# The first feed-forward in three products of high and low parts, its modulation units on TensorE's column groups

### What is the reference?

```python
def conv_ffn(h, w_up, conv_w, conv_b, w_down):        # first block; h: 256 x 1024
    u = depthwise_conv(h @ w_up, conv_w) + conv_b      # w_up: 1024 x 5632, three taps
    gate, val = jnp.split(u, 2, axis=-1)
    return (jax.nn.silu(gate) * val) @ w_down          # w_down: 2816 x 1024
...
cs = jax.nn.silu(c)
for l in range(2):                                     # second part
    mod = cs @ ada_w[l] + ada_b[l]                     # 1024 x 6144 for each l
...
```

### What was edited?

The list of split feed-forwards gets `ffn1` as a second member, and one wait takes another semaphore.

```diff
@@ -316,7 +316,7 @@
         w_hi = [(hi_a, hi_b)[i // 3][:, i % 3, :] for i in range(NHI)]
-        SPLIT = ('ffn2',)
+        SPLIT = ('ffn1', 'ffn2')
 
@@ -1806,7 +1806,7 @@
                     bank = A.full(act, ("ffn1", "gu", f))
                     if f >= 3:
-                        act.wait_ge(gT_ready, f - 2)
+                        act.wait_ge(hid_full, f - 2)
```

### Where does the old version spend its time?

How to read it: one execution, slowest core, us unless ns; L and a number is a source line. 1 busy time by engine, 2 the same in 40 slices (tenths; PEclk the granted TensorE clock), 3 DMA queues, 4 the chain that set the end, 5 groups by cost and what they waited for, 6 DMA issues and landing times.

```text
span 2272.7 us, 32238 instructions
## 1 busy us (share of the span) xinstructions
PE 2131.7 (94%) x13028; PEld 1794.5 (79%) x13028; DVE 1329.9 (59%) x2171; ACT 979.9 (43%) x1431; POOL 47.5 (2%) x73
## 2 busy tenths in 40 slices
PE   7899798889999899899999988999999999999998
PEld 5645787788888787799998767878888878788887
DVE  0332156325554412478860234889898989888896
ACT  2222423212111212343421223767686867677774
POOL 0000022110000000000000000000000000000000
PEclk8999699999999799899999987999999999999998
DMA  9421012238777542258893021999898989899993
GB/s 285 136 75 56 19 58 76 95 112 274 257 235 235 167 148 93 67 195 293 292 302 118 13 77 51 345 317 349 306 358 310 371 293 380 284 365 316 327 346 116
DMA packets 313731, 483.66 MB, mean 213 GB/s; under 512 B 14461, under 2 KB 202318, under 8 KB 313294
## 3 DMA queue, kind: packets, MB, share of 16 engines
q1 hardware_dynamic: 309920, 478.53, 61.5%
q10 hardware_dynamic: 3630, 2.67, 0.4%
HBM read 480.10 MB, written 1.05 MB: 212 GB/s over the span
## 4 chain that ended last, share of the span: by engine, by line
PE 89%; DVE 6%; ACT 3%; issue 1%; DMA 0%; SPq 0%; DVEq 0%; ACTq 0%
PE bank L686 15%; PE bank L1307 11%; PE bank L1309 11%; PE bank L1308 11%; PE bank L1122 7%; PE bank L1143 3%; PE bank L1199 2%; PE bank L665 2%; PE bank L950 2%; PE bank L1078 2%; PE bank L1081 2%; PE bank L1085 2%; PE bank L734 1%; PE bank L593 1%; PE bank L1329 1%
## 5 line engine op out<-in xcount | busy, mean ns | idle before, releaser
L2514 DVE TENSOR_TENSOR ring_parts<-ring,ring_parts 128x1024 fp32r<-128x1024 f32 x480 | 583.5, 1224 | 94.6 <-ACT ring_parts L1896 57.7
L1896 ACT ACTIVATE ring_parts<-ring 128x1024 fp32r<-128x1024 f32 x480 | 509.0, 1062 | 185.2 <-PE bank L1309 184.7
L686 PE MATMUL bank<-arena,ring 128*128 128x256 f32 (+1 forms) x1360 | 343.4, 411 | 7.0 <-ACT arena L1565 3.2
L686 PEld LDWEIGHTS bank<-arena,ring 128*128 128x128 f32 x1360 | 260.8, 194 | 78.6 <-issue 42.7
L1307 PE MATMUL bank<-ring_parts,xg_parts 128*128 128x512 f32 (+1 forms) x768 | 297.4, 387 | 24.0 <-DVE ring_parts L2514 15.4
L1309 PE MATMUL bank<-ring_parts,xg_parts 128*128 128x512 f32 (+1 forms) x768 | 290.5, 378 | 0.0
L1308 PE MATMUL bank<-ring_parts,xg_parts 128*128 128x512 f32 (+1 forms) x768 | 290.3, 378 | 0.0
L1307 PEld LDWEIGHTS bank<-ring_parts,xg_parts 128*128 128x128 f32 x768 | 147.7, 192 | 52.1 <-issue 24.1
L1309 PEld LDWEIGHTS bank<-ring_parts,xg_parts 128*128 128x128 f32 x768 | 147.4, 192 | 26.7
L1308 PEld LDWEIGHTS bank<-ring_parts,xg_parts 128*128 128x128 f32 x768 | 147.8, 192 | 25.3
L1122 PE MATMUL bank<-arena,ring 128*128 128x256 f32 x704 | 159.1, 385 | 1.2 <-ACT arena L1565 1.2
(11 more groups left out here) (354 smaller groups left out, 3314.5 us busy)
## 6 DMA issues: line engine op xcount, KB each, us to landing
ring<-in_moe_w_up_dram SPq DMA_DIRECT2D x176, 512.0 KB, 5.8
ring<-in_moe_w_gate_dram SPq DMA_DIRECT2D x152, 512.0 KB, 5.5
ring<-in_moe_w_down_dram SPq DMA_DIRECT2D x152, 512.0 KB, 5.5
ring<-in_ada_w_dram SPq DMA_DIRECT2D x48, 1024.0 KB, 5.3
ring<-in_w_in_dram SPq DMA_DIRECT2D x39, 1024.0 KB, 5.7
ring<-in_w_mod_dram SPq DMA_DIRECT2D x24, 1024.0 KB, 5.4
ring<-in_w_up_dram SPq DMA_DIRECT2D x22, 1024.0 KB, 5.2
ring<-in_w_out_dram SPq DMA_DIRECT2D x12, 1024.0 KB, 5.3
```

The source lines that it names most:

```text
L686: ins = mm(bank[:, 0:width], w[:, k, j * P:(j + 1) * P], h[:, k, 0:width], start=k == 0, stop=k == KT - 1)
L1896: F(wH[n % AHEAD], raw[n % HALVES], ACT.Copy).then_inc(wh_ready, 1)
L2514: V.tensor_tensor(wL[n % AHEAD], raw[n % HALVES], wH[n % AHEAD], ALU.subtract).then_inc(wl_ready, 1)
```

### How long did it take before?

| | us |
|---|---|
| median of 3 runs | 2268.1 (2266.5 to 2268.22) |
| the profiled execution | 2274.51 |
| its span in the trace | 2272.7 |
| PE busy | 2131.7 (94%) |
| DVE busy | 1329.9 (59%) |
| ACT busy | 979.9 (43%) |

### Faster or slower?

New time over old: 0.9906, so faster.

| | before | after |
|---|---|---|
| median | 2268.1 us (2264.2 to 2268.42, 5 executions) | 2246.49 us (2240.74 to 2251.83, 5 executions) |
| ratio | | 0.9906, 95% interval 0.9886 to 0.9927 |
| the profiled execution, its span | 2274.51, 2272.7 | 2243.01, 2241.2 |
| stage: first up product to first residual operation | 518.06 to 764.29, 246.2 us | 508.85 to 739.66, 230.8 us |
| rest of the span | 2026.5 us | 2010.4 us |

The two profiled executions lie 31.5 us apart, more than the medians, so a part of what the traces show belongs to these executions and not to the change.

The account below looks back on a forecast made before the run. TensorE was taken to bound the first feed-forward (busy 243.2 of 246 us). 40.6 us saved on products, less 24 for units and 3 for end and weights, gave 13.6; another 1 off for banks: 2255.5 us, range 2249 to 2263.

Parts of the forecast that it names:

- The products: First feed-forward: 528 products of 256 columns fall from 0.437 to 0.36 us each when split in three, 40.6 us less.
- The modulation units on TensorE: First feed-forward: 24 units move from VectorE onto TensorE at 1.0 us each, 24 us more; summing products unchanged.
- the serial end: End of the first feed-forward: row products, copy, sum, then residual run one behind the other, about 2 us more.
- The step that failed: First feed-forward: gain reckoned from regular products and units, with no term for a wait at the old kernel's end.
- Costs that were expected: First feed-forward: about 2 us for the serial end, 1 us for early weights, 1 us for late bank releases.
- the first weights: Ahead of the norm before the first feed-forward: splitting the early weights late costs about 1 us.
- PSUM banks that VectorE would release late: Short, up-only steps of 7.1 us on TensorE: bank releases late by a few tenths, 1 us off the gain.
- VectorE and ScalarE kept up: First feed-forward: VectorE about 6.5 us and ScalarE about 5.4 us per step, against TensorE's 20 us per pair of steps.
- The four terms: First feed-forward: products 40.6 us less, units 24 us more, old end wait not counted, serial end, weights and banks 2, 1, 1.

Follow-up runs that it names:

- only the order changed: Kernel before, with the last 16 down products of the first feed-forward put ahead of the summing products of modulation unit 22: 2262.96 us, ratio 0.9976.
- those of the second: The changed kernel again, no edit, in one job with 17 executions of the kernel before (median 2265.5 us): 2248.8 us, ratio 0.9918.

### Why was the prediction right in direction and wrong in size?

The main cause of the measured gain is the split: TensorE bounds the first feed-forward, and 16 products of 256 columns take 5.85 us in three fp32r parts where they took 6.99 us in fp32. That is 1.14 us in each of 33 groups of 16, 37.5 us. The 24 modulation units (vectors of a later block, which VectorE summed beside TensorE before) now run on TensorE and take 25.7 us of it back. A wait at the end of the old feed-forward went as well, with a slow clock behind it, 4.4 us. The whole stage, from the first up product to the residual, went from 246.2 to 230.8 us, and was 230.7 us when the same kernel was run again. The forecast was 12.6 us less in all, to 2255.5 us, with a range from 2249 to 2263; the measured time was 2246.49.

**The products.** The prediction took 0.437 - 0.36 = 0.077 us for each of 528 products, 40.6 us. The measured 37.5 us are 3 less. It had set unlike places side by side: 16 fp32 products right behind a summing product (6.99 us) and 16 split ones right behind other wide products (5.76). Behind a sum or a unit the first products start late, in either kind. Like with like it is 6.99 against 5.86 there and 6.90 against 5.76 elsewhere (together 13.89 and 11.62 us for 32 products), 1.13 or 1.14 us a group. Right in kind, slightly too large.

**The modulation units on TensorE.** The prediction took 24 x 1.0 us from the one place where such a unit already ran. Measured: 1.00 us for the eight products and 0.07 more for the summing ones, 25.7 us. With only the units moved and the products left in fp32 the stage took 269.1 us, 22.9 more than before; 25.7 and 1.0 for the serial end, less the 4.4 us of the old wait, make 22.3. The units hide behind nothing. The Trainium skill, "TensorE: Matmul & The Clock Gate", section "Packing small matmuls — row/col tiling", says that products of few output partitions placed in different column groups run at the same time. The traces agree: eight products of 32 output partitions and 256 columns take 1.00 us, where eight full-width ones would take 8 x 0.437 = 3.5 us.

**The step that failed: a wait of the old kernel was left out of the sum.** The prediction built the old stage from its regular steps and compared regular step with regular step. It put at nothing what its end had beside them: in the last steps TensorE stood 2.76 us for VectorE's sum of a modulation unit, and behind the pause the granted clock was 0.50 for 3 us, in a stretch from 755.9 to 758.9, and 1.00 again from 759.3 on, so that the next 16 products took 8.67 us and not 6.99. Together 4.4 us, and the new kernel has neither, since VectorE sums no units there. With only the order changed at this place, and all else as before, the stage took 241.9 us, and the mean of 12 executions was 5 us under that of before (the median 2.5). The trace of before had it: TensorE's idle time ahead of the summing products is 6.2 us over both feed-forwards, and 2.8 of it is this one wait. The Trainium skill, "TensorE: Matmul & The Clock Gate", section "The HAM clock gate (the "warmup" mystery)", has TensorE at 1.2 GHz after an idle stretch; the trace agrees, with a granted clock of 0.50 behind the pause.

**Costs that were expected and mostly did not come.** The prediction took off 2 us for the serial end (the last modulation unit's products, copy and sum, one behind the other), 1 us for the first weights, split ahead of the norm, 1 us for PSUM banks that VectorE would release late. Measured: two waits of 0.50 us at the end; the residual's last step was 1 us later after TensorE's projection but stayed hidden under the sum of squares (6.01 us from its first matmul to the first up product in both traces); and no wait for a bank: the list of TensorE's waits in the stage has 2.2 us, 1.2 of it at the start, as before, and 1.0 the two waits at the end. So VectorE and ScalarE kept up, as the prediction said, with 127 and 107 us of work in 231.

Put together from the measured terms: 37.5 - 25.7 + 4.4 - 1.0 = 15.2 us, and the stage shows 15.4. The four terms were off by 3.1, 1.7, 4.4 and 3.0 us, and the errors partly cancelled: the sum missed the stage by 2.8.

**The norm behind the stage.** From the first residual operation to the next projection 21.0 us before and 19.2 after: the first sum of squares took 6.75 us before and 4.98 (5.06 when run again) after, and the granted clock over this stretch was 0.54 before and 0.59 after. With the order alone changed the sum took 5.50, with the units alone moved 5.76, with the split alone 5.25. This 1.8 us was not in the prediction at all; with one trace of the kernel before, whether it belongs to the change or to that execution is not shown.

**The rest, and the range.** Put right by the stage alone, the forecast is 2268.1 - 15.4 = 2252.7 us, and with the norm 2250.9, both inside the range. So the wait that was left out made the size wrong, and what carried the time below the range is not in the stage: stage and norm make 17.2 us, the medians of the first comparison 21.6, those of the second 2265.5 - 2248.8 = 16.7. All 22 timed executions of before have a mean of 2266.7 us and a standard deviation of 4.0, all 11 of the changed kernel 2246.9 and 4.1: 19.8 us apart, with about 3 us either way. The prediction had three executions of before, within 2 us of each other (2266.5 to 2268.22), and named no term for their spread; 17 more spread over 15 us (2259.69 to 2274.27). What moves, as far as the runs show, is how much of an execution runs at half clock: over these 17 the time falls by about 2 us for each 0.001 that the mean granted clock is higher (correlation -0.90). The second feed-forward has an example: the same waits in both kernels, and a clock that fell in one and not in the other. Before, then after:

```profile
1000.00:1025.00 25.00, 23.72 (x186) 23.52 (x185) 21.97 (x45) 10.83 (x15) 0.00 (x0) 0.93 0.81 265
```

```profile
973.80:998.80 25.00, 23.73 (x199) 23.52 (x198) 23.38 (x50) 11.28 (x16) 0.00 (x0) 1.00 0.87 286
```

One could think that split products leave the clock higher outside the stage, since the traces have 2026.5 us there before and 2010.4 after. The kernel that had only the units moved speaks against it: fp32 products, and 2009.2 us. The traces are also of single executions, and those with products split or units moved happen to be among the fastest of theirs, that of before slower than all its 22 others. Reckoned from the medians of one comparison (less the traced stage, and less the 1.8 us by which each time exceeds its span), the rest is 2017.5 us before, 2016.3 with the whole change, 2017.6 with the split alone, 2019.3 with the order alone, 2011.4 with the units alone (four executions, from 2280.06 to 2294.55 us). So the 16 us between the traces come nearly all of the executions. In the first comparison the same reckoning gives 2020.1 and 2013.9 us, 6.2 apart, and this carried the time below the range: 1.8 of it may be the norm, and the rest is, as far as the runs show, the spread of the executions, that is luck. Whether the 2.6 us between 19.8 and 17.2 are chance stays open; they lie inside the interval.

**What the two halves are worth.** The split alone, VectorE still summing the units, gave 2246.83 us, no slower than both together (2248.8 in the same comparison). The units alone cost 16.8 us (2282.33 against 2265.5). So the move of the units earned nothing that could be measured; its stage is 3.4 us longer (230.8 against 227.4). It puts 25.7 us of work on TensorE, and takes away 14.7 us of waits for VectorE and the two stretches at half clock that follow such waits in the kernel with the split alone. Of these waits 5.1 us lie in the last steps, where a change of order alone removed the wait of the old kernel; the split alone with that order as well was not run.

### What carries over to other kernels?

Before summing the regular steps, look at the first and the last step of the stage: a wait of the other engine that a change removes there is part of the gain, with the slow clock behind it. Where one engine's step alternates short and long and another's is even, each can wait for the other in turn, and the larger of the two sums is too low a bound: with 9.2 us of VectorE work in each of 22 steps a pair took 19.4 us and not 18.4, and with the start and the end the stage took 227 us, not 203. Compare products at like places: behind a summing product 16 of them took 0.1 us more, in either kind. And ask for the spread of the kernel before over many executions before giving a range: three within 2 us said nothing of the 15 us over which it moves.

### What was not expected of the hardware?

- Behind the column-group products the second full-width fp32r product starts 0.22 us after the first, not 0.12, once each time (0.20 behind a summing product of one column): 5.86 against 5.76 us for 48.
- A pause of 2.76 us of TensorE was followed by 16 products in 8.67 us in place of 6.99, with a granted clock of 0.50 for 3 us of them; where the pause was taken away, they took 6.99. With the split alone, a wait of 2.22 us was followed by 0.50 as well.
- What lies ahead of the stage, with the same TensorE instructions, took 508.8 and 513.1 us in two executions of the changed kernel, at granted clocks of 0.93 and 0.91, and 518.1 us at 0.91 in the kernel before.
